# A hybrid decoder layer on one core: input-embedding rows turned and multiplied earlier, and a reordered hand-over from the last expert to the gate

### Which function is being tuned?

```python
def decoder_layer(x, p, buf, chunk_len, ...):
    mix, new_buf, v = token_mixers(rms_norm(x, norm_mix_g), buf, chunk_len, ...)
    h = x + mix
    h = h + hierarchical_moe(rms_norm(h, norm_ffn_g), ...)
    gate = jax.nn.sigmoid(rms_norm(h, norm_ple_g) @ w_ple_gate)
    h = h + (p @ w_ple_proj) * gate
    return h, new_buf, v

def hierarchical_moe(c, w_rg, b_rg, w_re, b_re, w_gate, w_up, w_down):
    ...
    for e in range(N_EXPERTS):
        h = jax.nn.silu(xf @ w_gate[e]) * (xf @ w_up[e])
        y = y + combine[:, e:e + 1] * (h @ w_down[e]).astype(jnp.float32)
    return y.astype(c.dtype).reshape(n, t, d)

# reference(): y_prompt = rms_norm(hp, norm_final_g), y_sample = rms_norm(hs, norm_final_g)
```

### What does the change do?

Around the routing: the rows of tiles 0 to 3 of p are turned in two groups ahead of the last output product (`embed_turned`), into free columns of `act` (`early_hi`, `early_lo`), and split there by one copy and one subtraction for two tiles. The embedding's products are cut into halves and parts and go in the order of tiles 0, 2, 1, 3, 4, with three pairs of PSUM banks instead of two. The low half of unit N_MOE is made in two pieces around the norm of the last tile. 16 filler products stand behind the products of tile 3.

Around the last expert: VectorE copies the half result of expert 14 ahead of `hidden_low` and of the low half of unit N_GATE-1, and ScalarE instead of VectorE copies the spilled rows' result. SyncE waits itself for the scatters and no longer for a GpSimd instruction behind them. GpSimd instead of VectorE makes the low half of unit N_GATE. The `last_product` and `last_add` of tiles 0, 1 and 2 stand ahead of `head`, with 6 and 9 filler calls in place of 18. At the end two sigmoids stand earlier on ScalarE, and one of its five scalings of left halves is on VectorE (`left_scale`).

```diff
@@ -95,12 +95,17 @@
 STACKED_OUT = [q for q, (_, t, _, _) in enumerate(GATE_OUT) if t == TILES - 1]
 FINISH = [TILES - 1, 0, 1, 2, TILES - 2]
 LAST = FINISH[-1]
+VECTOR_LEFT = 2
+LAST_ADD = [1, 2, 3, 7, 9]
+PAIR_ADD = [4, 5, 6, 8, 10]
 MIX_BANKS = [0, 1, 5, 0, 1]
 CT_BANKS = [6, 7, 1, 6, 7]
 O_BANKS = [2, 3, 4, 5, 0, 3, 4, 2, 3, 4]
 B_LO = 32
 B_ROWS = B_LO + 2
 QUARTER = 4
+EMBED = [0, 2, 1, 3, 4]
+EMBED_AT = [1, 3, 0, 3, 3]
 LANE = 32
 LANES = P // LANE
 LOGIT_AT = 256
@@ -108,9 +113,9 @@
 MIX, FFN, GATE, FINAL = range(4)
 N_LISTED = N_LATE + 5
 SP_LIST, SP_ROWS, SP_GATE, SP_UP, SP_INNER, SP_DOWN = range(1, 7)
-SP_ROWS_SB, SP_SILU, SP_INNER_SB = range(1, 4)
+SP_ROWS_SB, SP_SILU, SP_INNER_SB, SP_RES = range(1, 5)
 GENERAL = 6 + 1 + OVERFLOW_MAX + 6
-SP_PICKED, SP_LISTED, SP_MUL, SP_RES = range(TILES, TILES + 4)
+SP_PICKED, SP_LISTED, SP_MUL = range(TILES, TILES + 3)
 
 
 def expert_at(s):
@@ -207,6 +212,8 @@
         xhi, xlo = (s[:, X_AT:HT_AT].rearrange("p (c n) -> p c n", c=DC) for s in (act_hi, act_lo))
         thi, tlo = (s[:, HT_AT:P_AT].rearrange("p (c n) -> p c n", c=CB) for s in (act_hi, act_lo))
         phi, plo = (s[:, P_AT:P_AT + 2 * TOKENS].rearrange("p (c n) -> p c n", c=2) for s in (act_hi, act_lo))
+        early_hi = [act[:, at:at + D // 2] for at in (P_AT + 2 * TOKENS, P_AT + 2 * TOKENS + D // 2)]
+        early_lo = [act[:, at:at + D // 2] for at in (2 * DC * SEQ - D // 2, DC * TOKENS + P_AT)]
         xg = two[:, 0:D]
         res = two[:, D:2 * D]
         stn = two[:, 0:2 * C].rearrange("p (i c) -> p i c", i=2)
...
@@ -425,6 +432,13 @@
         def pt_out(t):
 
             return bank[2 + t // 2][:, (t % 2) * 2 * P:(t % 2 + 1) * 2 * P]
+
+        def embed_rows(t):
+
+            if t == TILES - 1:
+                return phi[:, :, t * P:t * P + rows(t)], plo[:, :, t * P:t * P + rows(t)]
+            return (s[t // 2][:, t % 2 * 2 * P:(t % 2 + 1) * 2 * P].rearrange("p (c n) -> p c n", c=2)
+                    for s in (early_hi, early_lo))
 
         def windows(b, q):
 
@@ -494,9 +508,9 @@
                 return lo_dve, n + 1
             if n < N_LOW:
                 return lo_pool, n - DVE_LOWS + 1
-            if n == N_GATE + 2:
-                return lo_pool, N_LOW - DVE_LOWS + 1
-            return lo_dve, DVE_LOWS + n - N_LOW + (1 if n < N_GATE + 2 else 0) + 6 * d
+            if n in (N_GATE, N_GATE + 2):
+                return lo_pool, N_LOW - DVE_LOWS + 1 + (n - N_GATE) // 2
+            return lo_dve, DVE_LOWS + n - N_LOW + (n < N_GATE + 2) - (n > N_GATE) + 6 * d
 
         def wait_used(eng, n, d=0):
             signal, value = used(n)
...
-            sp.wait_ge(pairs_full, 1)
+            sp.wait_ge(scattered, 16 * (STEPS - 1))
+            sp.wait_ge(spill_out, 32)
             for half_of, signal in ((slice(0, C), head_in), (slice(C, D), pair_in[0])):
                 sp.dma_start(pair_rows[0].rearrange("p (k d) -> p k d", k=2)[:, :, half_of],
                              pairs[0:2 * P, :].rearrange("(n k) d -> n k d", k=2)[:, :, half_of]).then_inc(signal, 16)
             for t in range(1, TILES):
-                if t >= 2:
-                    sp.wait_ge(*low_done(N_GATE + t - 2))
+                sp.wait_ge(*low_done(N_GATE + t - 2))
                 sp.dma_start(pair_rows[t][0:rows(t), :],
                              pairs[2 * P * t:2 * (P * t + rows(t)), :].rearrange("(n k) d -> n (k d)", k=2))\
                   .then_inc(pair_in[t], 16)
 
             for i, t in enumerate(FINISH):
                 sp.wait_ge(y_sb, i + 1)
-                sp.wait_ge(y_left, i + 1)
+                sp.wait_ge(y_left, i + 1 if i < VECTOR_LEFT else i)
                 y = out["y_prompt"][0, t * P:(t + 1) * P] if t < TILES - 1 else out["y_sample"].rearrange("b s d -> (b s) d")
...
@@ -918,10 +933,12 @@
             nc.gpsimd.memset(token[:, 2:3], 0.0).then_inc(v_free, 1)
             scatter(STEPS - 3)
             scatter(STEPS - 2)
-            g.wait_ge(spill_dve, SP_RES)
+            g.wait_ge(spill_act, SP_RES)
             nc.gpsimd.indirect_dma_start(pairs.rearrange("n (j d) -> (n j) d", j=LANES),
                                          bass.IndirectOffsetOnAxis(spill_at[:, 1:2], 0), spill_res, None,
                                          bounds_check=last_quarter, oob_is_err=False).then_inc(spill_out, 16)
+            g.wait_ge(lists_in, 3)
+            split_low(N_GATE)
 
             def overflow_gather(j):
 
@@ -954,9 +971,7 @@
                     nc.gpsimd.memset(token[:, 0:1], 0.0).then_inc(v_free, 1)
                     with g.If(jobs_n > j + 1):
                         overflow_gather(j + 1)
-            g.wait_ge(scattered, 16 * (STEPS - 1))
-            g.wait_ge(spill_out, 32)
-            nc.gpsimd.memset(token[:, 1:2], 0.0).then_inc(pairs_full, 1)
+                nc.gpsimd.memset(token[:, 1:2], 0.0).then_inc(pairs_full, 1)
             split_low(N_GATE + 2)
 
             def root_of(w, t, signal, eps_count):
...
@@ -1187,10 +1202,22 @@
                     .then_inc(part_sb, 1)
 
             act.wait_ge(store, 16 * (3 + DEC_BATCH))
+            def embed_high(i):
+
+                act.wait_ge(pt_ps, i + 1)
+                if i == 2:
+                    to = embed_rows(TILES - 1)[0]
+                    copy(to, pt_out(TILES - 1).rearrange("p (c n) -> p c n", c=2)[:, :, 0:SAMPLE]).then_inc(pt_hi, 1)
+                    return
+                copy(early_hi[i], bank[2 + i]).then_inc(pt_hi, 1)
+
             for t in range(TILES):
+                if t == TILES - 1:
+                    embed_high(0)
                 if t >= 2:
                     logit_parts(t - 2)
                 if t == TILES - 1:
+                    embed_high(1)
                     split_high(N_MOE)
                 act.wait_ge(o_add, TILES + t + 1)
                 act.wait_ge(sq_done, TILES + t)
@@ -1200,10 +1227,7 @@
                     router_input(t - 1)
                 if t == 2:
                     split_high(N_PROJ)
-            for t in range(TILES):
-                act.wait_ge(pt_ps, min(2 * (t // 2) + 2, TILES))
-                copy(phi[:, :, t * P:t * P + rows(t)],
-                     pt_out(t).rearrange("p (c n) -> p c n", c=2)[:, :, 0:rows(t)]).then_inc(pt_hi, 1)
+            embed_high(2)
             logit_parts(TILES - 2)
             router_input(TILES - 1)
             logit_parts(TILES - 1)
@@ -1215,10 +1239,13 @@
                 nc.scalar.activation(arg, arg, ACT.Exp).then_inc(exp_done, 1)
 
             exponential(r4[:, 0, :, :], 1)
-            def embedded(t):
-
-                act.wait_ge(pp_ps, t + 1)
-                copy(PP[0:rows(t), t, :], pair[(3, 0)[t % 2]][0:rows(t), :]).then_inc(pp_sb, 1)
+            def embedded(i):
+
+                t = EMBED[i]
+                if t == 0:
+                    act.wait_ge(r_ps, TILES)
+                act.wait_ge(pp_ps, i + 1)
+                copy(PP[0:rows(t), t, :], pair[EMBED_AT[i]][0:rows(t), :]).then_inc(pp_sb, 1)
 
             for t in range(TILES - 1):
                 embedded(t)
@@ -1281,6 +1308,8 @@
                 copy(spill_h, bank[5][:, 0:P]).then_inc(spill_act, 1)
                 hidden_high(e0)
                 result(step_unit(e0, 5), e0 - 1)
+                act.wait_ge(spill_pe, SP_DOWN)
+                copy(spill_res, bank[2][:, 0:2 * P]).then_inc(spill_act, 1)
 
             gather_high(0)
             embedded(TILES - 1)
...
@@ -1381,6 +1412,7 @@
             normed_high(1, GATE)
             gate_square(2)
             normed_high(2, GATE)
+            load_final_gain()
             gate_sigmoid(1)
             gate_square(3)
             normed_high(3, GATE)
@@ -1400,11 +1432,10 @@
             left_norm(0)
             gate_sigmoid(8)
             right_square(7)
+            gate_sigmoid(9)
             left_norm(1)
-            gate_sigmoid(9)
+            gate_sigmoid(10)
             right_square(8)
-            left_norm(2)
-            gate_sigmoid(10)
             right_square(9)
             right_square(10)
             left_norm(3)
@@ -1659,17 +1690,41 @@
                 apply_norm(t, FFN, two[:, (t % 2) * D:(t % 2 + 1) * D]).then_inc(norm_done, 1)
 
 
+            def embed_low(i):
+
+                v.wait_ge(pt_hi, i + 1)
+                if i == 2:
+                    p_hi, p_lo = embed_rows(TILES - 1)
+                    nc.vector.tensor_tensor(p_lo, pt_out(TILES - 1).rearrange("p (c n) -> p c n", c=2)[:, :, 0:SAMPLE],
+                                            p_hi.bitcast(F32), ALU.subtract).then_inc(pt_lo, 1)
+                    return
+                nc.vector.tensor_tensor(early_lo[i], bank[2 + i], early_hi[i].bitcast(F32), ALU.subtract).then_inc(pt_lo, 1)
+
+            def half_low(n, i):
+
+                v.wait_ge(hi_done, n + 1)
+                wait_used(v, n - SPLIT)
+                at = slice(i * (UNIT // 2), (i + 1) * (UNIT // 2))
```

(172 more changed lines are left out.)

### Where does the old version spend its time?

How to read it: one execution, slowest core, us unless ns; L and a number is a source line. 1 busy time by engine, 2 the same in 40 slices (tenths; PEclk the granted TensorE clock), 3 DMA queues, 4 the chain that set the end, 5 groups by cost and what they waited for, 6 DMA issues and landing times.

```text
span 604.8 us, 9493 instructions
## 1 busy us (share of the span) xinstructions
PE 585.1 (97%) x3295; PEld 489.8 (81%) x3295; DVE 498.9 (82%) x560; ACT 357.4 (59%) x378; POOL 195.0 (32%) x224
## 2 busy tenths in 40 slices
PE   8999999999999899999999999999999999899994
PEld 6999978987887678888888888888888888687783
DVE  4689997997644766999999999999998986888476
ACT  6722424425535627778777777777787775632256
POOL 8063955995200020123322322321321410321124
PEclk9999999999999889999999999999999999999997
DMA  9988211026252437899999999999999986880004
GB/s 249 284 225 310 71 69 53 18 79 231 80 178 88 140 122 264 305 318 403 394 378 374 379 395 372 394 387 382 386 366 384 397 306 233 268 296 0 1 1 156
DMA packets 74920, 147.21 MB, mean 243 GB/s; under 512 B 10012, under 2 KB 21884, under 8 KB 74431
## 3 DMA queue, kind: packets, MB, share of 16 engines
q1 hardware_dynamic: 68133, 132.69, 62.0%
q0 software_dynamic: 5008, 9.55, 4.2%
q10 hardware_dynamic: 1746, 4.53, 2.3%
HBM read 140.70 MB, written 14.00 MB: 256 GB/s over the span
## 4 chain that ended last, share of the span: by engine, by line
PE 81%; DVE 9%; ACT 2%; POOL 2%; issue 2%; DMA 2%; POOLq 0%; ACTq 0%; DVEq 0%
PE pair L2105 21%; PE pair L2107 20%; PE pair L2106 20%; PE pair L2194 7%; PE pair L2129 4%; DVE pair L1523 2%; PE pair L2182 1%; PE pair L2114 1%; PE pair L2115 1%; PE pair L2509 1%; DMA raw<-pairs 1%; ACT act L997 1%; DMA pairs<-wide,conv 1%; POOL lo L698 1%; POOL two L740 1%
## 5 line engine op out<-in xcount | busy, mean ns | idle before, releaser
L1451 DVE TENSOR_TENSOR lo<-raw,hi 128x2048 fp32r<-128x2048 f32 x104 | 235.8, 2290 | 40.9 <-ACT hi L997 40.4
L997 ACT ACTIVATE hi<-raw 128x2048 fp32r<-128x2048 f32 (+1 forms) x114 | 215.0, 1902 | 51.2 <-PE pair L2107 31.3
L2105 PE MATMUL pair<-hi,act 128*128 128x512 f32 (+1 forms) x580 | 232.6, 401 | 0.8 <-issue 0.5
L2107 PE MATMUL pair<-hi,act 128*128 128x512 f32 (+1 forms) x580 | 226.2, 390 | 0.0
L2106 PE MATMUL pair<-lo,act 128*128 128x512 f32 (+1 forms) x580 | 226.0, 390 | 0.0
L2105 PEld LDWEIGHTS pair<-hi,act 128*128 128x128 f32 (+1 forms) x580 | 109.1, 188 | 29.0 <-DVE lo L1451 3.4
L2107 PEld LDWEIGHTS pair<-hi,act 128*128 128x128 f32 (+1 forms) x580 | 109.1, 188 | 23.8
L2106 PEld LDWEIGHTS pair<-lo,act 128*128 128x128 f32 (+1 forms) x580 | 109.4, 189 | 20.9
L997 ACT ACTIVATE act<-pair 128x1024 fp32r<-128x1024 f32 (+3 forms) x50 | 38.0, 773 | 67.3 <-PE pair L2129 42.3
L891 POOL DMA_INDIRECT pairs<-two,few x15 | 38.2, 2549 | 105.2 <-DVE two L1817 105.2
L1523 DVE SCALAR_TENSOR_TENSOR pair<-conv,vecs,pair 128x512 f32<-128x512 f32 x104 | 69.5, 746 | 0.0
(11 more groups left out here) (300 smaller groups left out, 597.8 us busy)
## 6 DMA issues: line engine op xcount, KB each, us to landing
raw<-in_w_exp_gate SPq DMA_DIRECT2D x32, 1024.0 KB, 11.8
raw<-in_w_exp_up SPq DMA_DIRECT2D x32, 1024.0 KB, 11.6
raw<-in_w_exp_down SPq DMA_DIRECT2D x32, 1024.0 KB, 12.6
h<-in_x_prompt SPq DMA_DIRECT2D x8, 512.0 KB, 6.4
raw<-in_w_in SPq DMA_DIRECT2D x8, 512.0 KB, 7.6
raw<-in_w_in SPq DMA_DIRECT2D x4, 1024.0 KB, 8.2
raw<-in_w_out SPq DMA_DIRECT2D x4, 1024.0 KB, 9.6
raw<-in_w_ple_gate SPq DMA_DIRECT2D x4, 1024.0 KB, 8.7
```

Of the source, the lines that this page charges most:

```text
L997: return nc.scalar.activation(out_, in_, ACT.Copy)
L1451: nc.vector.tensor_tensor(lo[:, n % SPLIT, :], raw[:, n % RAW, :], hi[:, n % SPLIT, :].bitcast(F32), ALU.subtract).then_inc(lo_dve, 1)
L2105: mm(out_, x_hi, w_hi, start=start, stop=False)
L2107: return mm(out_, x_lo, w_hi, start=False, stop=stop)
```

### What were the times without the change?

| | before |
|---|---|
| median of 3 executions | 607.9 us (607.27 to 609.49) |
| profiled execution, device time | 606.56 us |
| its span | 604.8 us |
| TensorE (PE) busy | 585.1 us, 97% |
| VectorE (DVE) busy | 498.9 us, 82% |
| ScalarE (ACT) busy | 357.4 us, 59% |
| GpSimd (POOL) busy | 195.0 us, 32% |
| granted TensorE clock, mean | 0.986 |
| TensorE's share of the chain that ended last | 81% |

### Did it help?

New time over old: 1.0041, so close to no change.

The changed kernel took 610.83 us in the median of 6 executions (607.66 to 611.59), the kernel before 607.88 us: the ratio is 1.0041, with a 95% interval of 1.0022 to 1.0060. It is slower by about 2.5 us by that ratio (the two medians lie 2.95 us apart), where 602.5 us was forecast.

The account below looks back on a forecast made before the run. TensorE was taken to set the pace from step 0 of the experts to the gate's last product. Gains 1.9 + 0.9 + 2.0 + 0.8 = 5.6 us took 607.9 to 602.3 us; likeliest 602.5, range 599.8 to 606.0 us.

Parts of the forecast that it names:

- TensorE can turn the gathered rows 1.9 us earlier: Routing: with most embedding products moved into idle time before the logits, the turn follows the gather at once, gaining 1.9 us.
- The head comes 0.9 us earlier: Hand-over: earlier scatters, but VectorE must finish three last additions first; the head's additions, before at 530.74, start 0.9 us earlier.
- The scatters go out about 1.5 us earlier: Hand-over, start of the chain of scatter, read back and head's additions: the scatters can go out about 1.5 us earlier.
- The gate gains about 2.0 us once the additions and a product group are gone from it: Behind the head: two additions leave VectorE's path, a 1.19 us product group and its 1.14 us wait leave TensorE's; about 2.0 us.
- The end gains 0.8 us: End of the kernel: the last sigmoid, at 597.72, starts behind a scaling that now sits elsewhere, gaining 0.8 us.
- The way to the other side: Fillers keep TensorE's queue busy or fail to hold the clock; step 0 no earlier, gate's first products half rate: 609.5 us.

### Why was the prediction wrong?

The main cause of the slower time is the low half of unit N_GATE on GpSimd (a subtraction that leaves the low part of 128x2048 weights). It reads two SBUF tensors, and VectorE's low half of the next unit reads two as well; the second to start stood still until the first was done, and VectorE's took 6.30 us where it takes 2.28. That part alone, put into the kernel before, raised its time from 607.56 to 609.72 us (ratio 1.0041, 1.0020 to 1.0063), and the whole change raised it by the same ratio. With the low half back on VectorE the changed kernel took 606.52 us (0.9993, 0.9970 to 1.0016), and with it still on GpSimd but started behind VectorE's low half 606.04 us (0.9983), so it is the overlap that cost, and not the engine. This is what "SBUF — State Buffer" of the Trainium skill, section "Who interferes with whom", says: a VectorE instruction with two SBUF inputs contends with a GpSimd instruction that reads SBUF. By that rule, and by the exclusive lock that the page describes, the ends can be worked out, and the traces agree: 521.57 + 4.55 + 2.3 = 528.4 us, where VectorE's instruction was recorded as ending at 528.27.

A second cost, the three last additions in front of the head, is only in part shown. With GpSimd's part undone the kernel took 606.52 us with three in front and 604.51 us with one (0.9951, 0.9932 to 0.9970), and with GpSimd's part kept 610.83 and 607.85 us. But from the end of the last expert to the gate's last product the profiled executions took 73.9 and 73.6 us in the first pair and 77.6 and 76.3 us in the second. So the traces show 0.3 to 1.3 us for the order of the additions; most of the lead of the one-in-front runs was there before the additions. In ratios, with both parts undone the rest of the change takes 0.49% off (about 3.0 us), three additions in front bring 0.42% back and GpSimd's low half 0.48%. Undone in the other order it is 0.59% for GpSimd's low half and 0.31% for the additions, and each figure is uncertain by about 0.2%.

What the rest gains was gained ahead of the last expert's end and not behind it. There the profiled execution with both parts undone was 3.65 us ahead of the kernel before (519.62 against 523.27), while from there to the gate's last product it took 73.6 us against 72.6 us, and from there to the end of the span the two differ by less than 0.1 us.

By steps:

- *TensorE can turn the gathered rows 1.9 us earlier.* The size was off in the measured execution: it started 0.3 us earlier, at 222.39, behind fillers of 4.34 us that ran partly at half rate. The prediction had the fillers as a risk and not in its sum. Without them the median was the same 610.83 us, as the turn then ran at half rate, 1.94 instead of 1.04 us. In the profiled executions of the kernel with both parts undone and of three others with the fillers, the granted clock stayed at 1.00 there, and the turn started between 219.75 and 220.78. The place of the old turn moved with the clock as well. In the kernel before, with half rate at 206 to 210 and 216 to 220, it stood at 222.73; in the execution that had only GpSimd's low half added to that kernel, with half rate only up to 209, at 221.19. The gain therefore depends on the clock that an execution happens to get, on either side; how often it is reached was not measured.
- *The head comes 0.9 us earlier.* This is the step that failed: it came 5.66 us later. Two terms were wrong. GpSimd's low half was not in the sum, as if it cost VectorE nothing once it had left VectorE's queue; it cost 6.30 - 2.28 = 4.0 us on the way to `last_low`, the low part of the last expert's rows, on which the last products and so the head's additions wait. The three last additions took no more than 0.6 us off the 1.5 us that the earlier scatters were to give. Even with GpSimd's part undone they took 5.5 us for 3.8 us of work, because each waited for a TensorE product and TensorE, after 2.47 us without work, ran at a granted clock of 0.66 in that stretch.
- *The scatters go out about 1.5 us earlier.* The loads behind them were issued only 0.5 us earlier, at 524.11 instead of 524.63. GpSimd began the first of the last two scatters 1.3 us earlier, but it took 2.43 us instead of 0.97, so that the second, which the loads wait for too, went out at 519.73, no earlier than the 519.58 of the kernel before.
- *The gate gains about 2.0 us once the additions and a product group are gone from it.* The size was about right. From the gate's first product to its last the time fell from 59.9 to 58.4 us, with the first products at half rate (0.78 and 0.63 us each), since the late head had let the clock fall, and to 57.4 us with GpSimd's part undone. But the group was misread: the one of 1.19 us with a wait of 1.14 us belongs to tile 3 and stayed, and only its wait went; the one that moved in front is that of tile 2, 1.07 us. And what left the gate was paid for in front of the head: from the last expert's end to the gate's last product no profiled execution with a part of the change took less than 73.6 us, where the kernel before took 72.6 us.
- *The end gains 0.8 us.* It gained nothing: from the last product to the end of the span it is 8.9 us in both. The last sigmoid now follows the last product by 0.4 instead of 1.8 us, but three squares of ScalarE and the additions on VectorE still stand between it and the last root.
- *The way to the other side* was named as fillers in the queue and a late head that lets the clock fall, ending at 609.5 us. The late head was real and the gate's first products did run at half rate, but the head was late for another cause than the one given, a collision on VectorE that the prediction does not name. That this figure came near the measured time is luck in good part.

### What carries over to other kernels?

Before work that reads SBUF goes from VectorE to GpSimd, look at what VectorE does in that stretch: an instruction of it with two SBUF inputs has to be priced as if it stood behind the moved one in a single queue, and one with an input in PSUM need not: in this kernel those kept their 1.28 us. Starting the moved work later may only move the collision to the next such instruction. When a change joins several parts, price each by the wait that ends last where it acts: here a gain of about 0.5% was hidden under costs that came out larger. And before a difference of medians is put down to an edit, look in the traces whether it arises behind the place where the edit acts.

### What did the runs show of the hardware?

- Two elementwise instructions of 128x2048 f32 with both inputs in SBUF, on VectorE and GpSimd at once, ran one after the other in each of the traces: VectorE 2.28 became 6.30 us in three kernels and 4.82 us in one, and GpSimd's 4.55 became 6.61 and 5.50 us when VectorE was first. Which engine waited was set by which started first. VectorE's instructions with one input in PSUM kept their 1.28 us beside it.
- A smaller instruction suffers as much as a large one: an addition of 128x512 that takes 0.75 us took 3.43 us, because GpSimd's instruction still had 2.9 us to go.
- GpSimd's indirect scatter seems to wait for VectorE in the same way. It took 0.97 us in the kernel before, with only small VectorE instructions beside it, and 2.43 us in the changed kernel, in which VectorE's low half of N_GATE-1 ran until 518.57; the scatter's span ended at 519.42, 0.85 us later. With GpSimd's low half undone the two ended at 517.00 and 517.84, and with both parts undone at 515.71 and 516.55, again 0.84 us apart. No run isolated this, so it remains a reading of the traces.
- Executions of one kernel differed in their mean granted clock: the one execution of the changed kernel at 607.66 us had 0.994 and the others, at 610.74 to 611.59 us, had 0.986.
